# Retention stage of a two-layer diffusion step: order of loads, state products, masks and modulation pieces

## The chip, the cores and the metric

The kernel runs on one core of a Trainium2 chip. The metric is the device time of one execution in microseconds (us), the median of several runs. The engines are TensorE (PE, with its weight loads as PEld), VectorE (DVE), ScalarE (ACT), GpSimd (POOL) and SyncE (SP), which here issues the DMAs.

## What is computed

The reference is a trunk of two layers over 128 context tokens and 256 latent tokens of width 1024. Each layer has a modulated norm, one input projection, three mixers side by side (retention, differential attention, gated DeltaNet), a merge and an expert layer. The change lies in the retention mixer, here cut to its core (4 heads, keys of 128, values of 256, run forwards and backwards):

```python
def step(s, xs):
    qc, kc, vc = xs
    a = jnp.einsum('bhqd,bhkd->bhqk', qc, kc) * intra
    o = jnp.einsum('bhqk,bhkv->bhqv', a, vc) + jnp.einsum('bhqd,bhdv->bhqv', qc, s) * q_dec
    s = s * c_dec + jnp.einsum('bhkd,bhkv->bhdv', kc * k_dec, vc)
    return s, o

log_gamma = jax.nn.log_sigmoid(lw['ret_decay'].astype(F32))
o_ret = rmsnorm(or_f + flip(or_b), lw['ret_norm']).reshape(B, L, BRANCH_W) * jax.nn.silu(r_g)
mod = jax.nn.silu(cond) @ lw['w_mod'] + lw['b_mod']
```

The final context states (`s`, both directions) are an output, `new_state_ret`. The last line, the modulation, is needed by later stages of the layer; a third of it is worked out inside the retention stage to fill TensorE's gaps.

## The kernel before

The program loops twice over a row of stages (one per layer), each a block in which every engine has its own program; a stage begins when all engines have finished the one before. The stage here is `stage_retention`. Tokens are three tiles of 128 (one context, two latent), and the chunked scan of the reference is done as one masked product over all tokens plus a product with the old latent states `S0`.

Within the stage each engine works in the order in which its program is written, and semaphores tie them together:

- SP loads the decays `LG`, the norm's weights `NWR` and the old states `S0` (1 MB), all on the semaphore `loads`; then `sp_mod` loads the bias and the eight pieces of modulation weights (`MODW`, 1 MB each, two slots, `mod_used` frees a slot). Then it begins the load of 2 MB for the next stage (`begin_ahead`), stores the modulation rows, waits for `statecopy`, stores the new states (L720) and waits for it.
- TensorE transposes queries and keys (L836), makes the scores of head 0 (L844 to L846), three pieces (`pe_mod`, L436: sixteen matmuls into one bank), and then for each head: the next head's scores, one piece, and after the wait for `evacuated` of the head before, the inner product (masked scores times values, banks 6 and 7, L861 to L865) interleaved with the cross product (queries times `S0`, banks 0 and 1, L867). `out` signals both. Behind the heads come the eighth piece and the eight state products (L876).
- VectorE waits for all three loads (L772 follows), works out log gamma (`log1p_parts`, up to L779, signalled by `lg`), multiplies the gates `Zf` by the norm's weights (L782), adds three pieces (`dve_mod`, L447 and L448), applies the triangles to the decay tables (L786 to L788), makes the decayed keys `KD` with eight operations (L791), masks head 0 (L800 to L803), and then for each head: masks the next, adds one piece, evacuates the cross product (four operations, L818). Mean and norm follow (L669, L676, L680).
- ScalarE copies the transposes (L729), makes the exponentials of the tables (L736 to L739) and of the small decays `DEC` (L741), copies the inner product of each head (L754 to L756) once `out` has come, squares for the norm (L661), and copies the new states out of their banks at the end (L763).
- GpSimd has nothing to do in this stage. It works in the stages around it: L298 (a subtraction in the projection) and L1236 (in the DeltaNet's preparation, the multiplication of the gates by that mixer's norm weights) are its lines that are named below.

Of the kernel before, what the change touches and what calls it, by code (L numbers as in the profile page):

```python
# [11 lines left out]
ALU = mybir.AluOpType  # L12
ACT = mybir.ActivationFunctionType
# [132 lines left out]
def build(nc, I, O, debug=None):  # L146
    ctx = ExitStack()
    with ctx:
# [268 lines left out]
        def sp_mod(sp, s, l, col):  # L417

            sp.dma_start(MODR, I["b_mod"][l, col:col + 2 * D].partition_broadcast(2)).then_inc(s["mod_bias"], 16)
            for m in range(PIECES):  # L420
                if m >= 2:
                    sp.wait_ge(s["mod_used"], m - 1)
# [267 lines left out]
        def stage_retention(l, ahead):  # L690
            s = signals(MOD_SIGNALS + "loads chain squares mean root lgin lgexp lg tables transposed copied scores masked"
                           " out intra evacuated kd states statecopy stored ahead")
# [14 lines left out]
            scale = R_DK ** -0.5  # L707
            with nc.Block(no_gpsimd_drain=True) as block:
                @block.sync
                def _(sp):  # L710
                    sp.dma_start(LG, I["ret_decay"][l].rearrange("d h -> (d h)").partition_broadcast(P))\
                        .then_inc(s["loads"], 16)
                    sp.dma_start(NWR, I["ret_norm"][l].partition_broadcast(P)).then_inc(s["loads"], 16)
                    sp.dma_start(S0, I["state_ret"][0, l].rearrange("d h k v -> k (d h) v")).then_inc(s["loads"], 16)
                    sp_mod(sp, s, l, 2 * D)
                    sp.wait_ge(s["mod_used"], PIECES)
                    begin_ahead(sp, s, ahead)
                    sp_mod_store(sp, s, 2 * D)
                    sp.wait_ge(s["statecopy"], 4)
                    sp.dma_start(O["new_state_ret"][0, l].rearrange("d h k v -> k (d h) v"), ST).then_inc(s["stored"], 16)  # L720
                    sp.wait_ge(s["ahead"], 4 * 16)
                    sp.wait_ge(s["stored"], 16)

                @block.scalar
                def _(act):
# [7 lines left out]
                    act.wait_ge(s["lg"], 1)  # L733
                    for h in range(R_HEADS):
# [4 lines left out]
                        nc.scalar.activation(DT[:, h, 0, :], TRI[:, TRI_OFF_B, :], ACT.Exp, scale=b)  # L739
                    for g in range(8):  # L740
                        ins = nc.scalar.activation(DEC[:, g, :], POS[:, 0:6], ACT.Exp, scale=LG[:, g:g + 1])  # L741
                    ins.then_inc(s["tables"], 1)

# [7 lines left out]
                    for h in range(R_HEADS):  # L751
                        act.wait_ge(s["out"], h + 1)
# [8 lines left out]
                    for b in range(4):  # L761
# [5 lines left out]
                def _(dve):  # L767
# [15 lines left out]
                    for m in range(3):  # L783
                        dve_mod(dve, c, s, m, MP)
# [1935 lines left out]
```

## Time and profile before

| | us |
|---|---|
| median of 3 runs | 4495.28 (4492.65 to 4495.36) |
| the profiled execution | 4497.48 |
| its span on the core | 4495.7 |
| PE busy / DVE / ACT / POOL | 3880.3 / 2788.9 / 1543.5 / 1682.6 |
| mean granted TensorE clock (1.00 is full speed, 2.4 GHz) | 0.935 |

The page of the profile gives the busy time of each engine; it is an average over stages of very different kinds. The retention stage is best read from the timelines of its engines, which list the instructions in order of time, merged where they follow each other, with the idle time ahead of them and what ended it.

### The profile page before, as it was taken

The numbers are of one execution on the slowest core, as the hardware profiler recorded it, in microseconds if no ns is written. First come the engines' busy times: TensorE is split into PE (matmuls) and PEld (weight loads), VectorE is DVE, ScalarE is ACT, GpSimd is POOL, SyncE is SP. The second block draws the span as 40 slices with busy tenths as digits, with TensorE's granted clock in tenths as the row PEclk, the third lists the DMA queues.
The fourth block names the chain that finished last, engine by engine and source line by source line (L and its number), as shares of the span: only waits on it lengthen the run. The fifth ranks groups of instructions, "written<-read, shape, count | busy, mean of one in ns | idle before, by whom it ended". The sixth has DMA issues, their size and how long they took to land. (4 is left out here: it accounts for less than half of the span.)

```text
span 4495.7 us, 62373 instructions
## 1 busy us (share of the span) xinstructions
PE 3880.3 (86%) x21144; PEld 3302.5 (73%) x21144; DVE 2788.9 (62%) x5880; ACT 1543.5 (34%) x3122; POOL 1682.6 (37%) x1456
## 2 busy tenths in 40 slices
PE   5787878889799979999957869688897998799998
PEld 3565867778788868888635648577786887688876
DVE  3235754554378876669932357545543898776798
ACT  2335332324321372224423353323233214622244
POOL 2351534544334204345422505345443332133453
PEclk8899978999899999999978999799998999999999
DMA  6333311114339739999753333111153396499997
GB/s 214 118 131 105 124 39 44 51 52 171 117 109 349 268 131 358 353 360 367 299 198 123 122 117 112 39 44 57 52 180 109 138 348 242 161 359 354 359 370 273
DMA packets 334638, 844.71 MB, mean 188 GB/s; under 512 B 30636, under 2 KB 122876, under 8 KB 331772
## 3 DMA queue, kind: packets, MB, share of 16 engines
q1 hardware_dynamic: 258324, 555.91, 35.1%
q0 software_dynamic: 73728, 268.47, 15.9%
q10 hardware_dynamic: 2304, 16.78, 0.9%
q8 instruction: 152, 2.49, 0.2%
q14 instruction: 130, 1.06, 0.1%
HBM read 803.73 MB, written 37.32 MB: 187 GB/s over the span
## 5 line engine op out<-in xcount | busy, mean ns | idle before, releaser
L2312 PE MATMUL bank<-work,weight_ring 128*128 128x256 f32 x4096 | 905.1, 379 | 1.6 <-ACT gates_z L2412 1.6
L2312 PEld LDWEIGHTS bank<-work,weight_ring 128*128 128x128 f32 x4096 | 777.7, 190 | 110.8 <-issue 1.9
L298 POOL TENSOR_TENSOR weight_ring_low<-weight_ring,weights_high 128x512 fp32r<-128x512 f32 x384 | 513.1, 1340 | 764.2 <-ACT weights_high L269 763.7
L269 ACT ACTIVATE weights_high<-weight_ring 128x512 fp32r<-128x512 f32 x384 | 240.0, 631 | 514.7 <-PE bank L323 274.0
L2328 PE MATMUL bank<-expert_low,expert_gates_split 128*128 128x512 f32 x1024 | 401.2, 392 | 0.0
L322 PE MATMUL bank<-weights_high,h_features_high 128*128 128x512 f32 x672 | 268.4, 399 | 37.9 <-POOL weight_ring_low L298 24.7
L2390 ACT ACTIVATE expert_high<-weight_ring 128x1024 fp32r<-128x1024 f32 x128 | 134.5, 1052 | 387.4 <-DMA weight_ring<-in_peer_v_dram 378.2
L323 PE MATMUL bank<-weights_high,h_features_low 128*128 128x512 f32 x672 | 265.0, 394 | 0.0
L326 PE MATMUL bank<-weight_ring_low,h_features_high 128*128 128x512 f32 x672 | 264.9, 394 | 0.0
L2584 DVE TENSOR_TENSOR expert_gates_split<-work,expert_gates_split 128x256 fp32r<-128x256 f32 x256 | 108.8, 425 | 243.6 <-ACT expert_gates_split L2398 239.3
L339 PE MATMUL bank<-h_features_high,weights_high 128*128 128x384 f32 x640 | 219.6, 343 | 20.2 <-POOL weight_ring_low L298 10.1
L2327 PE MATMUL bank<-expert_high,expert_gates_split 128*128 128x512 f32 x512 | 216.1, 422 | 19.8 <-DVE expert_low L2578 15.2
L2328 PEld LDWEIGHTS bank<-expert_low,expert_gates_split 128*128 128x128 f32 x1024 | 193.7, 189 | 35.9
L2327 PE MATMUL bank<-h_features_high,expert_gates_split 128*128 128x512 f32 x512 | 214.3, 419 | 4.5 <-DVE expert_gates_split L2584 4.5
L340 PE MATMUL bank<-h_features_low,weights_high 128*128 128x384 f32 x640 | 217.1, 339 | 0.0
L343 PE MATMUL bank<-h_features_high,weight_ring_low 128*128 128x384 f32 x640 | 216.9, 339 | 0.0
L2381 ACT ACTIVATE work<-bank 128x512 f32<-128x512 f32 x128 | 75.3, 588 | 389.7 <-PE bank L2312 389.7
L2329 PE MATMUL bank<-expert_high,expert_gates_split 128*128 128x512 f32 x512 | 201.3, 393 | 0.0
L2329 PE MATMUL bank<-h_features_high,expert_gates_split 128*128 128x512 f32 x512 | 200.0, 391 | 0.0
L1966 POOL TENSOR_TENSOR merge_weights_low<-weight_ring,merge_weights_high 128x512 fp32r<-128x512 f32 x96 | 140.6, 1488 | 156.0 <-ACT merge_weights_high L1978 156.0
L2390 ACT ACTIVATE h_features_high<-weight_ring 128x1024 fp32r<-128x1024 f32 x128 | 134.6, 1052 | 186.6 <-DMA weight_ring<-in_peer_v_dram 185.8
L1209 DVE SCALAR_TENSOR_TENSOR work<-bank,work 128x125 f32<-128x125 f32 (+2 forms) x576 | 188.0, 410 | 0.0
(433 smaller groups left out, 9240.4 us busy)
## 6 DMA issues: line engine op xcount, KB each, us to landing
weight_ring<-in_peer_u_columns_dram SPq DMA_DIRECT2D x256, 512.0 KB, 6.4
weight_ring<-in_peer_v_dram SPq DMA_DIRECT2D x256, 512.0 KB, 6.0
weight_ring<-in_w_in_dram SPq DMA_DIRECT2D x160, 512.0 KB, 5.3
weight_ring<-in_w_mod_dram SPq DMA_DIRECT2D x32, 1024.0 KB, 5.3
weight_ring<-in_branch_blocks_dram SPq DMA_DIRECT2D x48, 512.0 KB, 3.7
weight_ring<-in_w_mod_dram SPq DMA_DIRECT2D x32, 512.0 KB, 6.2
weight_ring<-in_peer_wq_dram SPq DMA_DIRECT2D x32, 512.0 KB, 5.4
merged<-gate_matrix_rest SPq DMA_DIRECT2D x32, 512.0 KB, 9.3
```

Of the source, the lines that this page charges most:

```text
L269: nc.scalar.activation(WH[:, k % HIGHS, :], RW[:, j, k, :], ACT.Copy).then_inc(s["high"], 1)
L298: ops.tensor_tensor(RWL[:, j, k, :], RW[:, j, k, :], WH[:, k % HIGHS, :].bitcast(F32), ALU.subtract)\
L322: nc.tensor.matmul(PS[3 * j + t], xh[:, k, rows], WH[:, k % HIGHS, :], start=(k == 0), stop=False)
L323: mm = nc.tensor.matmul(PS[3 * j + t], xl[:, k, rows], WH[:, k % HIGHS, :], start=False, stop=False)
L326: mm = nc.tensor.matmul(PS[3 * j + t], xh[:, k, rows], RWL[:, j, k, :], start=False, stop=(k == KT - 1))
L339: nc.tensor.matmul(out, WH[:, k % HIGHS, cols], HTH[:, k, :], start=(k == 0), stop=False)
L340: mm = nc.tensor.matmul(out, WH[:, k % HIGHS, cols], HTL[:, k, :], start=False, stop=False)
L2312: mm = nc.tensor.matmul(PS[4 + p % 2][:, b * DENSE:(b + 1) * DENSE], UR[:, q % RB, k * P:(k + 1) * P], HTF[:, k, :], start=(k == 0), stop= ...
L2327: nc.tensor.matmul(out, wh, hi[:, cs], start=(n == 0), stop=False)
L2328: nc.tensor.matmul(out, wh, lo[:, cs], start=False, stop=False)
L2329: mm = nc.tensor.matmul(out, wl, hi[:, cs], start=False, stop=(n == N_KEYS - 1))
L2390: nc.scalar.activation(VHI[n % 4], UR[:, q % RB, :], ACT.Copy).then_inc(s["v_high"], 1)
```

## The change

- SP: the decays get a semaphore of their own. The norm's weights and `S0` are issued behind the first two pieces (`others` in `sp_mod`). The new states are stored ahead of the modulation rows.
- VectorE waits only for the decays. `L782` moves to GpSimd, which waits for `lg` and the two loads and signals `weighted`; VectorE waits for that ahead of the mean.
- ScalarE makes the small decays first (signal `decs`) and the tables behind them.
- VectorE makes the decayed keys with two operations behind piece 0; TensorE makes the eight state products right behind, into banks 2, 7, 0 and 1, and ScalarE copies them out ahead of the heads.
- Two pieces stand ahead of the masks instead of three; the heads take 2, 2, 1 and 1, and none is left behind them.
- The inner product of a head is made whole, signalled by `inner`, and waits for `intra` (ScalarE's copies of the head before), not for `evacuated`; the cross product follows and waits for `evacuated`.

```diff
-def sp_mod(sp, s, l, col):
+def sp_mod(sp, s, l, col, others=lambda: None):
...
     for m in range(PIECES):
+        if m == 2:
+            others()
         if m >= 2:
...
 def stage_retention(l, ahead):
-    s = signals(MOD_SIGNALS + "loads chain squares mean root lgin lgexp lg tables transposed copied scores masked"
-                   " out intra evacuated kd states statecopy stored ahead")
+    s = signals(MOD_SIGNALS + "decay loads chain squares mean root lgin lgexp lg decs tables transposed copied scores"
+                   " masked inner out intra evacuated kd states statecopy stored ahead weighted")
     QT = UP[:, 0:1536].rearrange("p (h n) -> p h n", h=R_HEADS)
...
     scale = R_DK ** -0.5
+    MODS_FIRST, MODS_AT = 2, (2, 2, 1, 1)
+    STATE_BANKS = (2, 7, 0, 1)
+
+    def mods(h):
+
+        return range(MODS_FIRST + sum(MODS_AT[:h]), MODS_FIRST + sum(MODS_AT[:h + 1]))
+
+    assert mods(R_HEADS - 1)[-1] == PIECES - 1
     with nc.Block(no_gpsimd_drain=True) as block:
...
         def _(sp):
+            def norm_and_states():
+                sp.dma_start(NWR, I["ret_norm"][l].partition_broadcast(P)).then_inc(s["loads"], 16)
+                sp.dma_start(S0, I["state_ret"][0, l].rearrange("d h k v -> k (d h) v")).then_inc(s["loads"], 16)
+
             sp.dma_start(LG, I["ret_decay"][l].rearrange("d h -> (d h)").partition_broadcast(P))\
-                .then_inc(s["loads"], 16)
-            sp.dma_start(NWR, I["ret_norm"][l].partition_broadcast(P)).then_inc(s["loads"], 16)
-            sp.dma_start(S0, I["state_ret"][0, l].rearrange("d h k v -> k (d h) v")).then_inc(s["loads"], 16)
-            sp_mod(sp, s, l, 2 * D)
+                .then_inc(s["decay"], 16)
+            sp_mod(sp, s, l, 2 * D, norm_and_states)
             sp.wait_ge(s["mod_used"], PIECES)
             begin_ahead(sp, s, ahead)
-            sp_mod_store(sp, s, 2 * D)
             sp.wait_ge(s["statecopy"], 4)
             sp.dma_start(O["new_state_ret"][0, l].rearrange("d h k v -> k (d h) v"), ST).then_inc(s["stored"], 16)
+            sp_mod_store(sp, s, 2 * D)
             sp.wait_ge(s["ahead"], 4 * 16)
             sp.wait_ge(s["stored"], 16)
+
+        @block.gpsimd
+        def _(pool):
+            pool.wait_ge(s["lg"], 1)
+            pool.wait_ge(s["loads"], 2 * 16)
+            zg = Zf.rearrange("p (g n) -> p g n", n=R_DV)
+            nc.gpsimd.tensor_tensor(zg, zg, bc(NWR, TILES * R_HEADS), ALU.mult).then_inc(s["weighted"], 1)
...
             act.wait_ge(s["lg"], 1)
+            for g in range(8):
+                ins = nc.scalar.activation(DEC[:, g, :], POS[:, 0:6], ACT.Exp, scale=LG[:, g:g + 1])
+            ins.then_inc(s["decs"], 1)
             for h in range(R_HEADS):
...
                 nc.scalar.activation(E2[:, h, :], TRI[:, TRI_NEG, :], ACT.Exp, scale=b)
-                nc.scalar.activation(DT[:, h, 0, :], TRI[:, TRI_OFF_B, :], ACT.Exp, scale=b)
-            for g in range(8):
-                ins = nc.scalar.activation(DEC[:, g, :], POS[:, 0:6], ACT.Exp, scale=LG[:, g:g + 1])
+                ins = nc.scalar.activation(DT[:, h, 0, :], TRI[:, TRI_OFF_B, :], ACT.Exp, scale=b)
             ins.then_inc(s["tables"], 1)
+            for b in range(4):
+                act.wait_ge(s["states"], b + 1)
+                nc.scalar.activation(ST[:, 2 * b:2 * b + 2, :], PS[STATE_BANKS[b]].rearrange("p (g n) -> p g n", g=2),
+                                     ACT.Copy).then_inc(s["statecopy"], 1)
...
             for h in range(R_HEADS):
-                act.wait_ge(s["out"], h + 1)
+                act.wait_ge(s["inner"], h + 1)
                 hs = slice(h * R_DV, (h + 1) * R_DV)
...
             act_head_root(act, s, R_DV, COLS, range(TILES), 0)
-            for b in range(4):
-                act.wait_ge(s["states"], b + 1)
-                nc.scalar.activation(ST[:, 2 * b:2 * b + 2, :], PS[2 + b].rearrange("p (g n) -> p g n", g=2),
-                                     ACT.Copy).then_inc(s["statecopy"], 1)
...
-            dve.wait_ge(s["loads"], 3 * 16)
+            dve.wait_ge(s["decay"], 16)
             c.mark(nc.vector.tensor_scalar(LS, LG, -1.0, None, ALU.mult))
...
-            zg = Zf.rearrange("p (g n) -> p g n", n=R_DV)
-            c.mark(nc.vector.tensor_tensor(zg, zg, bc(NWR, TILES * R_HEADS), ALU.mult))
-            for m in range(3):
+            dve_mod(dve, c, s, 0, MP)
+            dve.wait_ge(s["decs"], 1)
+            for d in range(2):
+                ins = nc.vector.tensor_tensor(KD[:, d * R_HEADS:(d + 1) * R_HEADS, :],
+                                              PRJ[:, 0, 512:1024].rearrange("p (h n) -> p h n", h=R_HEADS),
+                                              bl(DEC[:, d * R_HEADS:(d + 1) * R_HEADS, POS_KF + d], P), ALU.mult)
+            ins.then_inc(s["kd"], 1)
+            for m in range(1, MODS_FIRST):
                 dve_mod(dve, c, s, m, MP)
...
             c.link(nc.vector.tensor_tensor(DT[:, :, 1, :], DT[:, :, 1, :], E2, ALU.add))
-            for g in range(8):
-                d, h = divmod(g, R_HEADS)
-                ins = nc.vector.tensor_scalar(KD[:, g, :], PRJ[:, 0, 512 + h * P:512 + (h + 1) * P],
-                                              DEC[:, g, POS_KF + d:POS_KF + d + 1], None, ALU.mult)
-            ins.then_inc(s["kd"], 1)
-
             def mask(h):
...
                     mask(h + 1)
-                dve_mod(dve, c, s, 3 + h, MP)
+                for m in mods(h):
+                    dve_mod(dve, c, s, m, MP)
                 dve.wait_ge(s["out"], h + 1)
...
                 dve.sem_inc(s["evacuated"], 1)
-            for m in range(3 + R_HEADS, PIECES):
-                dve_mod(dve, c, s, m, MP)
+            dve.wait_ge(s["weighted"], 1)
             dve_head_mean(dve, s, R_DV, COLS, range(TILES), TILES * R_HEADS)
...
             scores(0)
-            for m in range(3):
+            pe_mod(pe, s, 0, MP)
+            pe.wait_ge(s["kd"], 1)
+            for g in range(8):
+                h = g % R_HEADS
+                mm = nc.tensor.matmul(PS[STATE_BANKS[g // 2]][:, (g % 2) * 256:(g % 2) * 256 + 256], KD[:, g, :],
+                                      PRJ[:, 0, 1024 + h * R_DV:1024 + (h + 1) * R_DV], start=True, stop=True)
+                if g % 2:
+                    mm.then_inc(s["states"], 1)
+            for m in range(1, MODS_FIRST):
                 pe_mod(pe, s, m, MP)
...
                     scores(h + 1)
-                pe_mod(pe, s, 3 + h, MP)
-                if h >= 1:
-                    pe.wait_ge(s["evacuated"], h)
+                for m in mods(h):
+                    pe_mod(pe, s, m, MP)
+                if h == 0:
+                    pe.wait_ge(s["statecopy"], 4)
+                else:
+                    pe.wait_ge(s["intra"], h)
                 a = AT[:, h % 2, :]
...
                     nc.tensor.matmul(dst, a[:, 128 + n * P:256 + n * P], v[1], start=True, stop=False)
-                    nc.tensor.matmul(dst, a[:, 384 + n * P:512 + n * P], v[2], start=False, stop=True)
+                    mm = nc.tensor.matmul(dst, a[:, 384 + n * P:512 + n * P], v[2], start=False, stop=True)
+                mm.then_inc(s["inner"], 1)
+                if h == 0:
+                    pe.wait_ge(s["loads"], 2 * 16)
+                else:
+                    pe.wait_ge(s["evacuated"], h)
+                for n, t in enumerate(LATENT):
                     for d in range(2):
...
                 mm.then_inc(s["out"], 1)
-            for m in range(3 + R_HEADS, PIECES):
-                pe_mod(pe, s, m, MP)
-            pe.wait_ge(s["mod_added"], PIECES)
-            pe.wait_ge(s["kd"], 1)
-            for g in range(8):
-                h = g % R_HEADS
-                mm = nc.tensor.matmul(PS[2 + g // 2][:, (g % 2) * 256:(g % 2) * 256 + 256], KD[:, g, :],
-                                      PRJ[:, 0, 1024 + h * R_DV:1024 + (h + 1) * R_DV], start=True, stop=True)
-                if g % 2:
-                    mm.then_inc(s["states"], 1)
...
     s = signals(MOD_SIGNALS + "loads chain squares mean root transposed copied lamsum lamexp scores maxes exps"
```

## Rows read from the trace of the kernel before

**Rows 1.** The page: busy time, share of the span, instructions of each engine
```profile
PE 3880.3 (86%) x21144; PEld 3302.5 (73%) x21144; DVE 2788.9 (62%) x5880; ACT 1543.5 (34%) x3122; POOL 1682.6 (37%) x1456
```

**Rows 2.** Timeline of SP's queue, first pass: start us, us, engine, line, operation
```profile
177.30 0.38 SPq L714 DMA_DIRECT2D weight_ring<-in_state_ret_dram  x1
...
238.90 2.04 SPq L243 DMA_DIRECT2D weight_ring<-in_w_in_dram  x4
...
254.10 21.18 SPq L238 DMA_DIRECT2D weight_ring<-in_w_in_dram  x5
```

**Rows 3.** By tile, both passes: decay load and state store: duration ns, first and last start
```profile
L711 SPq DMA_DIRECT2D small<-in_ret_decay_dram x2: 346/346/346, 176.2 to 2419.1; - x2
...
L720 SPq DMA_DIRECT2D out_new_state_ret_dram<-weight_ring x2: 402/409/416, 248.7 to 2491.3; - x2
...
DMA to landing us min/median/max: 4.5/4.5/4.5
```

**Rows 4.** Timeline of TensorE: start us, us, what, idle before and its releaser
```profile
188.00 1.89 PE L436 MATMUL bank<-weight_ring,conditions 128*2 128x256 f32 x16 [6.73 <-DMA weight_ring<-in_w_mod_dram]
...
207.51 0.77 PE L844 MATMUL bank<-work 128*128 128x128 f32 x2 [6.58 <-DVE work L803]
...
209.91 1.88 PE L436 MATMUL bank<-weight_ring,conditions 128*2 128x256 f32 x16
...
226.39 0.70 PE L861 MATMUL bank<-work 128*128 128x256 f32 x2 [0.92 <-DVEq L822]
...
230.47 1.04 PE L436 MATMUL bank<-weight_ring,conditions 128*2 128x256 f32 x16
...
242.50 5.41 PE L876 MATMUL bank<-work 128*128 128x256 f32 x16 [3.85 <-DVE gdn_states L448]
```

**Rows 5.** Timeline of VectorE, same columns
```profile
184.97 0.17 DVE L772 TENSOR_SCALAR small<-small 128x8 f32<-128x8 f32 x1 [69.03 <-DMA weight_ring<-in_state_ret_dram]
...
190.02 3.35 DVE L782 TENSOR_TENSOR gates_z<-gates_z,small 128x3072 f32<-128x3072 f32 x1
193.29 1.30 DVE L447 TENSOR_TENSOR gdn_states<-gdn_states,bank 2x256 f32<-2x256 f32 x3
...
202.69 0.67 DVE L786 TENSOR_TENSOR work<-work,triangles 128x512 f32<-128x512 f32 x1
...
224.49 1.79 DVE L818 SCALAR_TENSOR_TENSOR merged<-bank,small,merged 128x256 f32<-128x256 f32 x4 [2.51 <-ACT merged L756]
...
228.69 0.42 DVE L448 TENSOR_TENSOR gdn_states<-gdn_states,bank 2x256 f32<-2x256 f32 x1
...
238.75 1.79 DVE L818 SCALAR_TENSOR_TENSOR merged<-bank,small,merged 128x256 f32<-128x256 f32 x4 [3.44 <-ACT merged L756]
...
243.75 4.84 DVE L680 SCALAR_TENSOR_TENSOR merged<-merged,small,gates_z 128x256 f32<-128x256 f32 x12
```

**Rows 6.** Timeline of ScalarE, same columns
```profile
179.89 1.28 ACT L732 ACT_TABLE_LOAD   x1
185.38 0.21 ACT L732 ACTIVATE small<-small 128x8 f32<-128x8 f32 x1 [4.21 <-DVE small L774]
...
194.83 1.61 ACT L741 ACTIVATE small<-positions,small 128x6 f32<-128x6 f32 x8
```

**Rows 7.** Stretches: window, length, busy time and count by engine, clock, DMA share, GB/s
```profile
190.00:190.50 0.50, 0.00 (x0) 0.00 (x0) 0.50 (x2) 0.36 (x2) 0.00 (x0) 0.50 0.09 29
...
216.00:238.00 22.00, 18.15 (x124) 13.04 (x126) 11.95 (x30) 5.46 (x23) 0.00 (x0) 1.00 0.33 108
```

**Rows 8.** Timelines in later stages where GpSimd and VectorE work side by side
```profile
623.24 6.67 POOL L1236 TENSOR_TENSOR gates_z<-gates_z,small 128x3072 f32<-128x3072 f32 x1 [25.13 <-DMA small<-in_gdn_norm_dram]
623.44 6.52 DVE L1310 TENSOR_SCALAR weight_ring<-weight_ring 128x48 f32<-128x48 f32 x1
...
694.21 1.93 POOL L1476 TENSOR_TENSOR weight_ring<-weight_ring,layer_tables 128x256 f32<-128x256 f32 x2
695.58 0.69 DVE L1722 TENSOR_TENSOR weight_ring<-weight_ring,bank 128x512 f32<-128x512 f32 x1
```

## The prediction, made before the changed kernel was run

> **What bounds the kernel now.** I read the page first: no engine is full over the span [rows 1], so the question is what ends last inside the one stage that the diff touches. The starts of the decay load and of the state store place that stage twice, at 176.2 to 254.1 us and again from 2419.1 [rows 2, 3]; the second pass repeats the first, so all that follows is worked out for the first and counted twice. Every stage is closed by a barrier, so what the stage loses in length the kernel loses.
>
> Inside it the timelines of the engines show three things. First, VectorE stands still until 184.97, because one wait covers three loads and the last of them is the 1 MB of old states [rows 5], although ScalarE had its table by 181.2 [rows 6]. Secondly, one head takes 7.13 us (evacuations at 224.49 and 238.75 are two heads apart [rows 5]), and it is a closed ring: nine matmuls of 4.0 us (226.39 to 230.47 [rows 4]), then the three copies of ScalarE, some 1.2 us, then the evacuation of 1.79 us [rows 5]. Thirdly, the tail: VectorE finishes at 243.75 + 4.84 = 248.6 [rows 5], but the state store is issued only at 248.7, lands 4.5 us later at 253.2 [rows 3], and the next stage issues its first load at 254.10 [rows 2]. So the store's wait ends last.
>
> **Decays alone.** The decay load has 4 KB; even at the 4.5 us of a whole megabyte [rows 3] it is there by 180.8, before the table (179.89 + 1.28 = 181.2 [rows 6]). From ScalarE's exponential (185.38) to the end of the log chain (190.02, where L782 starts) are 4.64 us [rows 5, 6]; the same chain now ends at 181.2 + 4.6 = 185.9. The eight small exponentials (1.61 us [rows 6]) come first, so the key decays are ready at 187.6.
>
> **Piece 0 and the weighted keys.** Piece 0 takes the third issue slot, 177.30, which the states had. They landed at 184.97 from it with 2 MB behind them; one MB alone takes 4.5 [rows 2, 3, 5]. So 181.8 to 185.0, and I take 184.3, near the row with the same company. TensorE's sixteen matmuls take 1.04 us at the high clock level (2.4 GHz) and 1.89 at the low one [rows 4]: done at 186.1 (185.3 to 186.9). VectorE adds it in 1.30 + 0.42 and gaps, 1.75 [rows 5]: 187.9. The new key product is two operations of 128x512, the form of L786 at 0.67 [rows 5]: 189.3. L782 (3.35 us [rows 5]) has left VectorE.
>
> **States, piece 1, masks.** The eight state matmuls took 5.41 us at a mixed clock [rows 4]; the bounds are 3.6 (eight ninths of a head's 4.0, at the high level) and 7.2 (twice that). TensorE comes from little work, as at 242.50, so I take 5.6: 195.0. Piece 1 then costs 1.04 to 1.89 on TensorE and 1.85 on VectorE: 198.0. ScalarE's copies of the states fall in here, where it waits for nothing else. The three table operations (3 x 0.67) and the first mask (the step from 224.49 to the last add at 228.69 less 1.79, 1.30 and a gap is 0.9 [rows 5]) end at 200.95. Before, the masks were there at 207.5 [rows 4], so this is 6.5 us early.
>
> **Head 0.** It now carries two pieces. Scores 2.4 (207.51 to 209.91 [rows 4]) to 203.5; piece 2 1.88 to 205.4; its add 1.85 to 207.3; piece 3 1.04 to 1.88; then nine matmuls, 4.0 at the high level and up to 8.0 at the low. The head's products end at T0 = 212.3 if the clock has risen by then, 217.3 if it never does before T0. Before, it rose during the same nine matmuls, after some 5 us of work from 207.5 on. Work now starts at 201.0 but is broken by 1.9 us for the add. I take 213.0. Before, T0 was 217.2 (238.75 less three periods and 0.2 [rows 5]) less the 1.2 of the copies, 216.1.
>
> **Heads 1 to 3.** With the inner product signalled alone, its copies run beside the cross product (four of nine matmuls, 1.75; the inner five are 2.2), and the next inner product doesn't wait for the evacuation. Head 1: scores to T0+1.05, piece 4 to 2.2; VectorE evacuates head 0 from 0.2 to 2.0, masks to 3.1, adds piece 4 to 4.8; only then piece 5 to 5.95 (all pieces share one bank), inner to 8.2, cross to 9.95. Head 2 has one piece: 1.05 + 1.15 + 2.25 + 1.75 = 6.2, and everything of VectorE is in time (evacuation 2.0, mask 3.1, add 4.8). Head 3 has a piece and no scores: 5.15. Sum 21.3, about the 21.4 of before (3 x 7.13 [rows 5]): the ring was shortened by 1.2 us a head, but two more pieces, 4.8 us in head 1 with the wait, were put in. T3 = 234.3, the last evacuation starts at 234.5 against 238.75 [rows 5]: 4.25 us early. From there to the last product of the norm were 248.59 - 238.75 = 9.84 us; the eighth add that stood in between was hidden by ScalarE's squares and table, so it stays 9.84: 244.35.
>
> **The end.** The store now leaves early, behind the 2 MB for the next stage. TensorE frees the last piece at T0 + 9.95 + 6.2 + 1.15 = 230.3 (before 238.9 [rows 2]). Three MB at no better than the 4.5 us that one takes alone [rows 3] land by 243.9, before 244.35, so VectorE closes the stage. Before, 0.9 us lay between landing and next issue; from a computing engine I take 0.6, bounds 0.5 and 0.9. Next stage: 245.0 instead of 254.1. **Gain 9.1 us a pass, 18.2 in all**: span 4495.7 to 4477.5, the profiled execution 4497.48 to 4479.3, and, as it lay 2.2 above the median of the runs, a median of 4495.3 - 18.2 = 4477.1.
>
> **What is added on GpSimd.** The multiplication L782 goes there. The same form (128x3072) took GpSimd 6.67 us in L1236 [rows 8]. It waits for the decays (185.9) and the states, which are now last of 3.3 MB. Before, the flow of as much had ebbed to 29 GB/s in the half microsecond from 190.0 [rows 7], so the start is 189.8 to 191 and the end 196.5 to 197.7. The norm needs it at 237: cover of 40 us. But while L1236 ran, a small 128x48 operation of VectorE took 6.52 us [rows 8], so the two stand in each other's way; L1722, which reads a bank, took only 0.69 beside GpSimd's work [rows 8], and the pieces' adds are of that kind. The key products end at 189.3, the table operations begin at 198.0: both just clear. The Trainium skill (SBUF — State Buffer, Who interferes with whom) says that a VectorE instruction with two SBUF inputs and a GpSimd instruction that reads SBUF exclude each other for a whole instruction, first come first served. By that rule, which the L1236 row bears out, the forecast hangs on the order at 189; the sum above is made with the good order.
>
> **Rivals.**
> (a) *GpSimd goes first.* If the states land before 188.6, the second key product waits until GpSimd is done, 188.6 + 6.7, and masks and all behind move by about 6.6 us: gain 2.5 a pass, 5 in all, 4490. For it: a distance of only a microsecond. Against it: the states are last in the queue, and the flow ended at 190. Chance 0.10.
> (b) *The clock rises late in head 0.* T0 at 216 to 217: gain 5 to 6 a pass, 4484. For it: the broken work. Chance 0.12.
> (c) *The early store closes the stage.* It would have to land after 244.35; at 246 the gain is 7.5 a pass, 4480. Chance 0.06.
> (d) *More than forecast*: states at 3.6 us and pieces at 1.04, 2 us more a pass, 4473. Chance 0.08.
> (e) *Slower*: the clock stays at its low level in the whole head loop, since pieces of little work and waits of 2.7 us stand between the products. Doubling TensorE's parts (T0 = 217.3; heads 14.7, 12.3 and 9.8, as the adds then hide) gives T3 = 254.0, next stage 264.6, 10.5 us worse a pass, 4516. It decides from about 9 us lost a pass, some half of the loop. Against it: before, the granted clock read 1.00 from 216 to 238 with waits of 2 us in each head [rows 4, 7]. Chance 0.02.
>
> **How the numbers follow.** The forecast, 4477 (4474 to 4480 by itself), has 0.62. The range takes in (a) to (d): 4472 to 4490. A difference of 0.2%, 9 us, is about what a measurement of this kernel can tell: faster by more 0.87, within it 0.11 (nearly all (a)), slower 0.02.
>
> **What would show it.** In the new trace: the log chain starts by 181.3 and ends by 186; key products over before GpSimd's multiplication starts; state matmuls from 189.4; first mask at 201; the last evacuation at 234.5; the store issued near 232.6 and landed before the norm ends; the stage 68.8 us long instead of 77.9. A key or table operation of several microseconds would show (a); matmul pieces of 1.89 us behind 206, (b); a stage that ends on a DMA, (c). The prediction is wrong as a whole if the stage still ends on the store.

## The result and the profile after

The median went from 4495.44 to 4487.47 us (20 runs of each). The ratio is 0.9981 with a 95% interval of 0.9975 to 0.9987, which is 8.5 us (5.8 to 11.2); the medians themselves are 8.0 us apart. A second set of runs gave 0.9979 (0.9971 to 0.9988). 18.2 us were forecast.

The page, against [rows 1]:

```profile
span 4483.5 us, 62363 instructions
...
PE 3888.1 (87%) x21144; PEld 3309.5 (74%) x21144; DVE 2778.3 (62%) x5866; ACT 1544.1 (34%) x3122; POOL 1694.9 (38%) x1458
```

Of the 12.2 us that the span is shorter, 10.6 lie where the change was made: the stage took 72.14 and 72.74 us in its two passes instead of 77.86 and 77.57. The other 1.6 us lie outside it and were not followed up. The two profiled executions are further apart than the medians, since the one of before lay 2.0 us above its median and this one 2.2 below. The first pass starts 1.46 us later than before (177.70 against 176.24). SP's queue, against [rows 2]:

```profile
177.70 0.34 SPq L725 DMA_DIRECT2D small<-in_ret_decay_dram  x1
...
181.44 0.37 SPq L723 DMA_DIRECT2D weight_ring<-in_state_ret_dram  x1
...
235.20 2.04 SPq L243 DMA_DIRECT2D weight_ring<-in_w_in_dram  x4
237.34 0.44 SPq L731 DMA_DIRECT2D out_new_state_ret_dram<-weight_ring  x1
...
249.84 2.08 SPq L238 DMA_DIRECT2D weight_ring<-in_w_in_dram  x4
```

The store is out at 237.34 and no longer last: it landed 9.5 us later in one pass and 10.6 in the other, so between 246.8 and 247.9 here, and the norm ended at 249.1. VectorE, against [rows 5]:

```profile
182.89 0.17 DVE L796 TENSOR_SCALAR small<-small 128x8 f32<-128x8 f32 x1 [2.28 <-ACT small L751]
...
187.27 1.30 DVE L449 TENSOR_TENSOR gdn_states<-gdn_states,bank 2x256 f32<-2x256 f32 x3
...
189.05 1.29 DVE L804 TENSOR_TENSOR work<-work,small 128x512 f32<-128x512 f32 x2
196.67 1.31 DVE L449 TENSOR_TENSOR gdn_states<-gdn_states,bank 2x256 f32<-2x256 f32 x3 [6.32 <-PE bank L438]
...
198.36 0.67 DVE L811 TENSOR_TENSOR work<-work,triangles 128x512 f32<-128x512 f32 x1
...
216.01 1.78 DVE L838 SCALAR_TENSOR_TENSOR merged<-bank,small,merged 128x256 f32<-128x256 f32 x4 [4.54 <-PE bank L903]
...
227.66 1.79 DVE L838 SCALAR_TENSOR_TENSOR merged<-bank,small,merged 128x256 f32<-128x256 f32 x4 [3.17 <-PE bank L903]
...
244.27 4.84 DVE L682 SCALAR_TENSOR_TENSOR merged<-merged,small,gates_z 128x256 f32<-128x256 f32 x12
```

Up to the first table operation, L811, it runs as forecast. Then the evacuations of heads 0 and 1 are 11.65 us apart, not 9.95. TensorE shows why, against [rows 4]:

```profile
195.56 1.05 PE L438 MATMUL bank<-weight_ring,conditions 128*2 128x256 f32 x16
201.50 0.77 PE L863 MATMUL bank<-work 128*128 128x128 f32 x2 [4.89 <-DVE work L822]
...
203.90 1.88 PE L438 MATMUL bank<-weight_ring,conditions 128*2 128x256 f32 x16
207.76 1.89 PE L438 MATMUL bank<-weight_ring,conditions 128*2 128x256 f32 x16 [1.97 <-DVE gdn_states L450]
...
216.99 1.05 PE L438 MATMUL bank<-weight_ring,conditions 128*2 128x256 f32 x16
220.78 1.89 PE L438 MATMUL bank<-weight_ring,conditions 128*2 128x256 f32 x16 [2.74 <-DVE gdn_states L450]
```

The same sixteen matmuls of a piece take 1.05 or 1.89 us. The granted clock in stretches (third column from the right, against [rows 7]):

```profile
200.00:213.00 13.00, 9.39 (x46) 5.04 (x47) 5.58 (x15) 0.00 (x0) 0.00 (x0) 0.51 0.48 151
216.00:220.00 4.00, 2.04 (x22) 0.93 (x21) 3.67 (x10) 0.00 (x0) 0.00 (x0) 1.00 0.13 31
220.00:224.00 4.00, 3.08 (x19) 1.47 (x20) 1.79 (x5) 0.00 (x0) 0.00 (x0) 0.60 0.68 232
```

Nearly all of head 0 ran at the low level (1.2 GHz), and it came back in head 1, right behind the wait for the add of piece 4.

This first pass is not the usual one. In the second, the clock rose during piece 2, was low again for the inner product of head 0, and head 1 was at the low level for longer:

```profile
2435.18 1.44 PE L438 MATMUL bank<-weight_ring,conditions 128*2 128x256 f32 x16
2438.61 1.12 PE L438 MATMUL bank<-weight_ring,conditions 128*2 128x256 f32 x16 [1.99 <-DVE gdn_states L450]
...
2450.27 1.89 PE L438 MATMUL bank<-weight_ring,conditions 128*2 128x256 f32 x16 [2.75 <-DVE gdn_states L450]
```

Stretches of the inner product of head 0 and of piece 5 in that pass:

```profile
2440.00:2442.00 2.00, 2.00 (x5) 1.64 (x6) 1.43 (x4) 0.00 (x0) 0.00 (x0) 0.50 0.93 298
...
2450.00:2454.00 4.00, 3.59 (x20) 1.87 (x21) 1.78 (x5) 0.00 (x0) 0.00 (x0) 0.50 0.65 218
```

In the second pass and in both of a_again, the same kernel run again, head 0 took 13.8 to 14.0 us from the first mask to the evacuation and head 1 13.1; in the first pass they took 15.6 and 11.65.

GpSimd had its multiplication just clear of VectorE's table operation at 198.36, which it missed by 0.27 us (by 0.53 in the second pass):

```profile
191.40 6.69 POOL L741 TENSOR_TENSOR gates_z<-gates_z,small 128x3072 f32<-128x3072 f32 x1 [21.21 <-DMA weight_ring<-in_state_ret_dram]
```

### The profile page after: what moved, and what is told of

Its sections match the earlier page's. It is cut to its first block and busy times, and to the rows that moved or that the text cites. A ratio compares the mean times of both kernels' runs of the same rounds, so it can differ in the third digit from the quotient of the medians.

```text
span 4483.5 us, 62363 instructions
## 1 busy us (share of the span) xinstructions
PE 3888.1 (87%) x21144; PEld 3309.5 (74%) x21144; DVE 2778.3 (62%) x5866; ACT 1544.1 (34%) x3122; POOL 1694.9 (38%) x1458
## 5 line engine op out<-in xcount | busy, mean ns | idle before, releaser
L339 PE MATMUL bank<-h_features_high,weights_high 128*128 128x384 f32 x640 | 219.4, 343 | 20.2 <-POOL weight_ring_low L298 10.1
L322 PEld LDWEIGHTS bank<-weights_high,h_features_high 128*128 128x128 f32 x672 | 128.1, 191 | 84.1 <-POOL weight_ring_low L298 52.3
```

Of the source, the lines that this page charges most:

```text
L322: nc.tensor.matmul(PS[3 * j + t], xh[:, k, rows], WH[:, k % HIGHS, :], start=(k == 0), stop=False)
L339: nc.tensor.matmul(out, WH[:, k % HIGHS, cols], HTH[:, k, :], start=(k == 0), stop=False)
```

## The experiments

All change the retention stage alone (x_banks and b_order also `pe_mod`, in a way that only this stage uses) and are compared with the changed kernel; a_again is the changed kernel itself. The table is read from the timelines of SP and VectorE: the length of the stage in its two passes, and from its start the first mask and the start of the evacuation of each head (first pass). The last column is the median and the ratio to the kernel before; where no ratio stands, it is the time of the one profiled execution, which says little by itself, as single executions of the changed kernel lie up to 16 us apart.

| run | stage, both passes | first mask | evacuations | us, ratio |
|---|---|---|---|---|
| before | 77.86, 77.57 | 30.2 | 41.1 48.3 55.4 62.5 | 4495.4 |
| changed | 72.14, 72.74 | 22.7 | 38.3 50.0 56.3 61.6 | 4487.5, 0.9981 |
| a_again | 73.18, 72.88 | 24.0 | 37.9 51.0 57.4 62.6 | 4484.3, 0.9979 |
| f_all | 67.09, 67.38 | 23.8 | 34.6 44.9 51.3 56.5 | 4470.0, 0.9942 |
| f_pre | 66.94, 66.74 | 23.8 | 34.6 44.8 51.1 56.4 | 4474.2 |
| f_gap | 70.36, 70.19 | 23.9 | 37.9 48.2 54.5 59.8 | 4476.0 |
| x_banks | 66.03, 67.72 | 24.0 | 34.7 43.9 50.2 55.5 | 4470.8, 0.9941 |
| e_norm_early | 77.46, 74.54 | 28.5 | 42.3 55.3 61.6 66.9 | 4490.9 |
| u_states | 70.16, 69.43 | 22.0 | 36.2 46.3 52.7 58.0 | 4483.2, 0.9975 |
| u_pieces | 72.31, 72.28 | 27.2 | 36.9 43.2 49.6 61.7 | 4478.9 |
| u_inner | 79.56, 79.12 | 24.2 | 39.3 53.0 60.2 69.0 | 4500.1 |
| u_decay | 76.92, 76.30 | 28.1 | 41.8 54.7 61.1 66.3 | 4496.7 |
| u_gates | 73.54, 73.38 | 24.1 | 38.2 51.4 57.7 63.0 | 4482.8, 0.9977 |
| b_order | 58.55, 60.34 | 18.1 | 27.2 36.4 42.7 48.0 | 4455.4, 0.9916 |

**Is it the clock? f_all, f_pre, f_gap.** Matmuls without use fill TensorE's gaps. The waits for the masks and for the adds all stay; the fillers write bank 2, so TensorE waits for the copies of the states ahead of them.

```diff
+def spin(n):
+    for _ in range(n):
+        nc.tensor.matmul(PS[2][:, 0:256], ID, TRI[:, 0:2, :].rearrange("p a n -> p (a n)"), start=True, stop=True)
...
+pe.wait_ge(s["statecopy"], 4)
+spin(11)                       # f_all, f_pre: ahead of the heads
 for h in range(R_HEADS):
...
     for m in mods(h):
+        if m == 3:
+            pe.wait_ge(s["statecopy"], 4)
+            spin(4)            # f_all, f_pre
+        if m == 5:
+            spin(6)            # f_all, f_gap
         pe_mod(pe, s, m, MP)
```

> The changed kernel with matmuls that do no work for the result (identity times a table, 128x256, into bank 2, which nobody reads any more) put into three gaps of TensorE: 11 ahead of the heads, 4 between pieces 2 and 3, 6 between pieces 4 and 5. No wait moves. Clock theory (the time missing against the forecast is TensorE at its low level in heads 0 and 1): the scores, both pieces and the inner product of head 0 run at the high level, some 4 to 5 us off head 0, and 1.7 us off head 1; the stage falls from 72.1 us to 65.5 to 67 us, the kernel by 10 to 13 us against the changed kernel. Rival (the waits for the adds alone cost the time): stage 72.1 to 72.6, kernel unchanged.

> Only the fillers ahead of the heads and between pieces 2 and 3 (11 and 4), none in head 1. Clock theory: head 0 gets 4 to 5 us shorter, head 1 keeps its stretch at the low level (1.7 us) unless the clock stays up by itself; stage 67 to 68.5 us. Rival (waits alone): 72.1 or a little more.

> Only the six fillers in the gap of head 1 between pieces 4 and 5. Clock theory: piece 5 takes 1.05 instead of 1.89 us, the inner product 2.2 to 2.9 less its extra 0.9, so 1.7 us off the stage: 70.4 us. Rival (waits alone): 72.1.

f_all gave 67.1 and 67.4 us, 5.1 and 5.4 less than the changed kernel, and 4470.0 us. TensorE of f_all:

```profile
199.34 0.39 PE L863 MATMUL bank<-work 128*128 128x128 f32 x2
...
200.52 1.05 PE L438 MATMUL bank<-weight_ring,conditions 128*2 128x256 f32 x16
201.70 1.99 PE L870 MATMUL bank<-triangles 128*128 128x256 f32 x8
203.62 1.05 PE L438 MATMUL bank<-weight_ring,conditions 128*2 128x256 f32 x16
```

Between the pieces lies the same wait, only filled, and everything is at the high level. f_gap took 1.8 and 2.6 us off (70.4, 70.2): its piece 5 took 1.04 us in both passes, and head 1 10.3 us instead of 11.65 and 13.05, while head 0 took 13.9, as in the usual pass. f_pre took all of it off without the fillers in head 1. There the gap was as long, and the clock stayed up:

```profile
210.20 1.04 PE L438 MATMUL bank<-weight_ring,conditions 128*2 128x256 f32 x16
213.99 1.05 PE L438 MATMUL bank<-weight_ring,conditions 128*2 128x256 f32 x16 [2.75 <-DVE gdn_states L450]
```

So a wait of 2.75 us can bring the low level and need not; below, the level stayed up behind 1.77 us in x_banks and fell behind 2.08 there and behind 2.90 in u_pieces. What decides between them is open. The rival, that the waits alone cost the time, is refuted: they are all still there in f_all.

**x_banks.** The odd pieces from 3 on get a bank of their own, so that the waits go. Piece 3 waits for the copies of the states instead, which frees that bank.

```diff
+MP2 = lambda j: PS[2][32 * j:32 * j + 2, 0:PIECE]
+MB = lambda m: MP2 if m % 2 and m >= 3 else MP
...
-    pe.wait_ge(s["mod_added"], m)
+    pe.wait_ge(s["mod_added"], m - 1)     # from piece 3 on
...
-pe_mod(pe, s, m, MP)
+pe_mod(pe, s, m, MB(m), True)
...
-dve_mod(dve, c, s, m, MP)
+dve_mod(dve, c, s, m, MB(m))
```

> The changed kernel with pieces 3, 5 and 7 in bank 2 (free since the states were copied), so that a piece waits only for the add of the piece before the last. Both theories expect a gain: the waits of 1.97 and 2.74 us between the pieces of heads 0 and 1 go. Rival (waits alone): 4.7 us off the stage, 67.4 us. Clock theory: the gap was also what kept or brought the low level, so 1.7 us more in head 1 and 1 to 2.5 us more in head 0: 63 to 65 us, unless the piece loads are then late. Kernel 13 to 18 us below the changed kernel by the clock theory, 9 by the rival.

66.0 and 67.7 us, 4470.8 us. Head 0 was over 3.6 us earlier in the first pass (evacuation at 34.7 instead of 38.3) and 3.0 in the second, but in head 1 the piece now waits for its weights instead, as its load can only start when a slot is freed. In the second pass the low level came back behind that wait, in the first it did not:

```profile
214.14 1.05 PE L440 MATMUL bank<-weight_ring,conditions 128*2 128x256 f32 x16 [1.77 <-DMA weight_ring<-in_w_mod_dram]
...
2443.46 1.89 PE L440 MATMUL bank<-weight_ring,conditions 128*2 128x256 f32 x16 [2.08 <-DMA weight_ring<-in_w_mod_dram]
```

That is the whole difference of 1.7 us between its passes. The 63 to 65 us of the clock theory were missed, for the reason that it had set apart: the load of the pieces is the new bound of head 1. This run does not tell the theories apart, since the 67.4 of the rival lies between its passes; f_all does.

**e_norm_early: does GpSimd exclude VectorE?** That is, does an operation of one not begin before one of the other has ended? GpSimd's multiplication here starts with the end of the log chain.

```diff
 sp.dma_start(LG, ...).then_inc(s["decay"], 16)
+sp.dma_start(NWR, I["ret_norm"][l].partition_broadcast(P)).then_inc(s["nwr"], 16)
...
-    pool.wait_ge(s["loads"], 2 * 16)
+    pool.wait_ge(s["nwr"], 16)
```

> The changed kernel with the 128 KB of norm weights loaded right behind the decays and GpSimd's multiplication waiting only for them and the log chain, no longer for the old states: it starts at the end of the log chain (about 187.4) instead of 191.4 and so stands beside the key products (189.05 to 190.35). Theory of exclusion (rival (a) of the prediction): the key products wait until GpSimd is done, 194.1, the state matmuls begin at 195.5 instead of 190.4, and the stage is about 5 us longer, 77 us. Rival (the two share without loss, or the key products are only slower by half): key products over by 191 to 191.5, stage 72.1 to 73.

It does. GpSimd started at 185.35, and the two key products, which take 1.29 us in the changed kernel, took 6.20:

```profile
185.19 1.30 DVE L449 TENSOR_TENSOR gdn_states<-gdn_states,bank 2x256 f32<-2x256 f32 x3
186.52 0.42 DVE L450 TENSOR_TENSOR gdn_states<-gdn_states,bank 2x256 f32<-2x256 f32 x1
186.96 6.20 DVE L804 TENSOR_TENSOR work<-work,small 128x512 f32<-128x512 f32 x2
...
185.35 6.67 POOL L741 TENSOR_TENSOR gates_z<-gates_z,small 128x3072 f32<-128x3072 f32 x1 [17.25 <-DVE small L799]
```

The four adds of piece 0, which read a bank, stood beside the same multiplication at their usual 1.30 and 0.42. The first mask came 5.8 and 4.4 us late. The stage was 77.5 us in the first pass and 74.5 in the second, where the clock stayed up in head 1: piece 5 took 1.04 us behind the same wait of 2.75 us, and the head 10.1 us instead of 13.0.

**u_states: are the early states a gain?** Products, copies and store at the end again, in banks that are free there.

```diff
-STATE_BANKS = (2, 7, 0, 1)
+STATE_BANKS = (2, 4, 5, 3)
...
-pe.wait_ge(s["kd"], 1)                    # ahead of piece 1, with the eight products
...
         mm.then_inc(s["out"], 1)
+pe.wait_ge(s["mod_added"], PIECES)
+pe.wait_ge(s["kd"], 1)                    # and the eight products
...
     act_head_root(act, s, R_DV, COLS, range(TILES), 0)
+for b in range(4):                        # the copies, from ahead of the heads
```

> The state products, their copies and the store put back to the end of the stage (banks 2, 4, 5, 3), all else as in the changed kernel. Theory that the early states are what gains (the store no longer ends the stage): the stage gets longer, 74 to 77 us. Theory that they cost as much ahead of the masks as they save at the end: the masks come some 5 us earlier (196.5 instead of 201.3), the products end 5 us earlier, and states, copies and store then take 5.2 + 1 + 4.5 us behind them: 68 to 71 us.

70.2 and 69.4 us: the stage is 2.0 and 3.3 us shorter than with early states, although it ends on the store again. And it met the exclusion too: with no states ahead of them the table operations came while GpSimd was still at work, and the first took 4.61 us instead of 0.67 (5.39 in the second pass).

```profile
192.06 4.61 DVE L811 TENSOR_TENSOR work<-work,triangles 128x512 f32<-128x512 f32 x1 [0.83 <-ACT work L761]
...
189.46 6.66 POOL L741 TENSOR_TENSOR gates_z<-gates_z,small 128x3072 f32<-128x3072 f32 x1 [20.93 <-DMA weight_ring<-in_state_ret_dram]
```

The parts of the stage say where the difference lies. The first mask came 0.7 and 0.9 us earlier than in the changed kernel, the end behind the last evacuation took 1.6 us more, and the heads took 2.9 and 4.0 us less. The last is TensorE's clock: piece 5 took 1.04 us in both passes, behind the same wait of 2.74 us, and head 1 10.1 us instead of 11.65 and 13.05. Whether the late states caused that, or chance did as in the second pass of e_norm_early, is open. So what is shown is that the early states save 1.6 us at the end and cost 0.7 to 0.9 ahead of the masks, the exclusion having eaten 3.9 and 4.7 us of what the late ones would have gained there. The medians don't tell the two kernels apart (4483.2 and 4487.5, ratio 0.9975 with 0.9963 to 0.9987), and the profiled execution was the second fastest of its ten; that late states are a gain is not shown.

**u_pieces.** Three pieces ahead of the masks, and the last head gets two.

```diff
-MODS_FIRST, MODS_AT = 2, (2, 2, 1, 1)
+MODS_FIRST, MODS_AT = 3, (1, 1, 1, 2)
```

> Three pieces ahead of the masks and 1, 1, 1, 2 in the heads. Clock theory: the first mask comes 3 us later, head 0 and head 1 lose a piece with its wait (3.9 us, and 4.6 with the low clock), the last head gets one (3.8 us): stage 70 to 71 us, and no low level after head 0. Rival (each piece costs the same wherever it stands): 72.1.

72.3 us in both passes, the rival's total, but not because a piece costs the same everywhere: against the first pass of the changed kernel the mask comes 4.5 us later, heads 0 and 1 are 5.9 and 5.3 shorter, and head 3 is 6.9 longer (49.6 to 61.7), with the low level behind its wait of 2.90 us. The clock theory had no low level there, and missed. Of these two placings neither is the better.

**u_inner.** The inner product is not signalled alone any more.

```diff
-pe.wait_ge(s["intra"], h)
+pe.wait_ge(s["evacuated"], h)
...
-mm.then_inc(s["inner"], 1)
...
-pe.wait_ge(s["evacuated"], h)            # ahead of the cross product
...
-act.wait_ge(s["inner"], h + 1)
+act.wait_ge(s["out"], h + 1)
```

> The inner product is no longer signalled alone: it waits for the evacuation of the head before, and ScalarE copies only after the cross product. By the forecast's terms the copies (1.1 us) come back into every head, and in heads 2 and 3 the wait for the evacuation (about 1 and 1 to 2 us) ahead of the inner product too: 4 to 7 us more a stage, 76 to 79 us. If single signalling was worth nothing: 72.1.

79.6 and 79.1 us, 6.6 more than the mean of the changed kernel's four passes (72.7) and a little above the 76 to 79 expected. Heads 2 and 3 take 7.1 and 8.8 us instead of 6.35 and 5.26. Of the parts that were undone, the single signal is the one that gains most.

**u_decay.** The old order of the loads and the old wait of VectorE.

```diff
+sp.dma_start(NWR, I["ret_norm"][l].partition_broadcast(P)).then_inc(s["loads"], 16)
+sp.dma_start(S0, I["state_ret"][0, l].rearrange("d h k v -> k (d h) v")).then_inc(s["loads"], 16)
-sp_mod(sp, s, l, 2 * D, norm_and_states)
+sp_mod(sp, s, l, 2 * D)
...
 dve.wait_ge(s["decay"], 16)
+dve.wait_ge(s["loads"], 2 * 16)
...
+pool.wait_ge(s["kd"], 1)
```

> The first part of the change undone in the changed kernel: the norm weights and old states are issued ahead of the pieces and VectorE waits for them again (GpSimd waits for the key products, so that it excludes none of them). By the forecast's first step the log chain ends 4 us later and everything up to the first mask with it: first mask at 27 us, stage 76 to 77 us. If that start was covered by the wait for piece 0 or for the tables anyway: 72 to 73 us. GpSimd's multiplication may then meet the table operations; that would show as one of them at several us and cost up to 3 us more.

76.9 and 76.3 us, 3.9 more than that mean, the first mask at 28.1. GpSimd ended before the table operations came. The log chain ended 4.6 us later than in the changed kernel. Piece 0, behind the states in the queue, came 5.8 us later too, but was done 0.3 us before the chain, so the chain set the start. The first step of the forecast holds. Undone one by one, the single signal and the loads are worth 10.5 us of the stage, where the whole change gave 5.3 and the fillers of f_all another 5.2; that these parts simply add up was not tried.

**u_gates.** The multiplication back on VectorE, behind the key products.

```diff
 ins.then_inc(s["kd"], 1)
+dve.wait_ge(s["loads"], 2 * 16)
+c.mark(nc.vector.tensor_tensor(zg, zg, bc(NWR, TILES * R_HEADS), ALU.mult))
```

> The gates' multiplication back on VectorE, behind the key products and after the loads, where VectorE of the changed kernel waits 6.3 us for piece 1 (190.35 to 196.67); GpSimd does nothing in the stage. Theory that the move to GpSimd gained its 3.35 us: stage 75 to 76.5 us. Theory that the new order hides it on either engine: the multiplication stands at 191.4 to 194.8, ahead of piece 1, and the stage is the changed kernel's, 72 to 73.2 us.

73.5 and 73.4 us, against 72.1 and 72.7 in the changed kernel's first profile and 73.2 and 72.9 in a_again. The stage is not the 75 to 76.5 us of the first theory, so the move to GpSimd gains at most some tenths in this order: VectorE has the time, and on GpSimd the multiplication runs beside operations that it may exclude.

**a_again and b_order.** The changed kernel again, and what the experiments point to put together (b_order): two banks, piece 1 ahead of the state products, and GpSimd held back until the first mask.

```diff
-pe_mod(pe, s, 0, MP)
+for m in range(MODS_FIRST):
+    pe_mod(pe, s, m, MP)
 pe.wait_ge(s["kd"], 1)
...
 pool.wait_ge(s["loads"], 2 * 16)
+pool.wait_ge(s["masked"], 1)
```

> The changed kernel again, beside the next one on the same chip. If the stage explains the whole difference, it lies 2 x 5.5 = 10 to 12 us below the kernel before (two stages of 72 us instead of 78), 4483 to 4486 where the kernel before has 4495; if its clock varies from one execution to the next, its runs spread more than those with the fillers did (5.6 us over five).

> The changed kernel with three things more: pieces 3, 5 and 7 in bank 2; piece 1 ahead of the state products on TensorE, where it waits anyway, so that the masks come while the state products run; GpSimd's multiplication waits for the first mask, so that it stands beside operations of VectorE that read a bank. Clock theory and exclusion together: first mask about 5 us earlier than in the changed kernel (18 to 19 us into the stage), no gap of TensorE before the heads and so the high level from the state products on, stage 56 to 60 us, kernel 24 to 30 us below the changed kernel. If the clock does not stay up, head 0 is 4 us longer; if the piece loads come late (a wait for weights in head 1), 2 to 4 us.

a_again took 4484.3 us, as expected. b_order took 58.6 and 60.3 us a stage and 4455.4 us, ratio 0.9916 (0.9903 to 0.9929): four times the gain of the change. How much each of its three edits gives was not separated. The masks are made while the state products run, and TensorE goes from these into head 0 without a gap and at the high level:

```profile
188.92 5.77 PE L879 MATMUL bank<-work 128*128 128x256 f32 x16
194.60 0.46 PE L868 MATMUL bank<-work 128*128 128x128 f32 x2
...
195.85 1.04 PE L440 MATMUL bank<-weight_ring,conditions 128*2 128x256 f32 x16
...
206.41 1.04 PE L440 MATMUL bank<-weight_ring,conditions 128*2 128x256 f32 x16 [1.83 <-DMA weight_ring<-in_w_mod_dram]
```

What is left in head 1 is the wait for weights; in the second pass, where it was 2.10 us, the low level came back with the piece behind it, and the head took 11.0 us instead of 9.2. The stages account for the totals: the changed kernel in a_again has 146.1 us in both, b_order 118.9, a difference of 27.2 where the medians have 28.9.

## Why the prediction was wrong, and where it was right

It forecast a gain of 18.2 us, 9.1 a pass; the stage gave 5.7 and 4.8, and the runs 8.5. The sign was right, and so was that VectorE and no longer the store ends the stage. The steps that failed are the times of TensorE's matmuls in head 0 and head 1. That the measured 4487.5 lies inside the stated range of 4472 to 4490 is no merit of the sum: the range reached so far up for rival (a), which did not happen. By its own steps (times from the stage's start; the forecast's by its own start at 176.24):

- *Decays alone*: right. Exponential at 4.95 (forecast 4.96), log chain over at 9.7 (9.7). u_decay shows it, with the order of the loads, to be worth 3.9 us.
- *Piece 0 and the weighted keys*: right in sum. The piece came earlier than I took it (182.6 on the clock of before, not 184.3) and at the high level, so the chain alone set the start; keys over at 12.6 (13.1).
- *States, piece 1, masks*: first mask began at 22.7 and 23.7 (23.8). The bound of 3.6 to 7.2 for the products held: 5.2 and 6.2.
- *Head 0*: this failed. From the first mask to the evacuation I had 13.2 us; it took 15.6 and 13.8. I chose T0 = 213.0 as if the clock rose soon after the first work and then stayed up. In the first pass it stood at 0.51 over 13 us; in the second it rose in piece 2 and was at 0.50 again from the end of piece 3 on, which had waited 1.99 us. Rival (b) named this mechanism, but not its size: on the forecast's clock T0 came at 214.4 and 213.6, not at 216 to 217.
- *Heads 1 to 3*: head 1 failed, and it is the larger miss in three of the four passes of this kernel. I had 9.95 us, all at the high level, in spite of 2.7 us of waiting between its pieces; it took 11.65 and 13.05. The low level in it cost 1.7 to 3.1 us, in a head for which rival (b) priced nothing; rival (e) had it, over all heads, at a chance of 0.02. The argument against it, in (e), was a misreading: that the clock had stayed up "with waits of 2 us in each head". Before, only one of the three waits ahead of an inner product was 2 us long; the others, among them the one of [rows 4], were half of that, and none was as long as 2.7:

```profile
219.26 0.70 PE L861 MATMUL bank<-work 128*128 128x256 f32 x2 [0.94 <-DVEq L822]
...
233.52 0.70 PE L861 MATMUL bank<-work 128*128 128x256 f32 x2 [2.00 <-DVEq L822]
```

  Heads 2 and 3 were right (11.6 in both passes; 11.35), and so was the point that two added pieces eat what the shortened ring gives: even in f_all, at the high level, heads 1 to 3 took 21.9 us, where they took 21.4 before.
- *The end*: right. 9.84 us from the last evacuation to the end of the norm, to the hundredth; 0.73 to the next stage (0.65); VectorE closes it, the store 1.2 to 2.3 us ahead of the norm's end. The store was issued at 235.9 on the clock of before, not near 232.6, as TensorE freed the last piece late.
- *GpSimd*: its start (13.7, forecast 13.6 to 14.8) and its 6.69 us were right, and so was the order of which rival (a) depended. Its distance to the table operations, 0.27 us, lay at the short end of what the forecast had (0.3 to 1.5); e_norm_early shows that (a) would have cost about 5 us. The row of L1310 that I took as bearing out the rule on two inputs does not do so: it is a TENSOR_SCALAR with one tile as its input. It shows that the two engines hold each other up; the rule itself is shown by L804 and L811.

The errors sum to the miss: in the first pass -1.1 at the masks, +2.4 in head 0, +1.7 in head 1, +0.3 behind, +0.1 at the end are 3.4 of the 3.4 missing; in the second -0.1, +0.6, +3.1, +0.3, +0.1, 4.0 of 4.0. The early mask of the first pass is an error the other way, which hid 1.1 us of what the heads missed. f_all and f_gap, which leave the waits for masks and adds as they are, show that these terms are TensorE's clock: with the fillers the stage is 67.1 to 67.4, better than the forecast's 68.8. The first pass of f_all has a mask 1.1 us later than that of the changed kernel and still ends 5.1 us earlier.

So the path was right and two terms of the sum were mis-sized, for one reason: matmul times taken from rows at the high level, for a stretch in which the change itself made TensorE wait. What exactly makes the clock fall behind one such wait and not behind another stays open. The 1.00 of [rows 7] was a property of the order of before.

The Trainium skill (TensorE: Matmul & The Clock Gate, HAM oscillation — how this bites in real kernels) describes kernels whose bursts of matmuls are parted by waits and start each burst throttled. The trace agrees for head 0, which starts at the low level behind 4.89 us of waiting, and for the piece at 220.78, behind 2.74; f_pre shows a wait of 2.75 us without it. The Trainium skill's rule of exclusion (SBUF — State Buffer, Who interferes with whom) is what e_norm_early and u_states show, at 4.9 and 3.9 us, for operations with both inputs in SBUF; that an operation with at most one input there is spared agrees with the adds of 1.30 and 0.42 us.

## What to carry to other kernels

Where a change moves or adds waits of TensorE, price its matmuls at both levels, stretch by stretch; a few matmuls without use in the gaps show in one run how much of a stage is clock, and work that has to be done anyway, as the state products of b_order, is the better filling. A wait that rows show to be harmless speaks only for waits as long, in an order as they stood. Work moved to GpSimd is only free while VectorE is not at an operation of the kind that it holds up; here that was two inputs in SBUF, held up by 4.9 us in e_norm_early, while adds that read a bank ran as ever.

## What was not expected

That the store no longer ends the stage is worth only 1.6 us at its end (u_states), and that run's stage was even 2 to 3 us shorter, by TensorE's clock in the heads. An equal wait of TensorE, 2.75 us, left the clock up in one run and down in another. And the kernels in which most of the low stretches were gone scattered less: five runs each of f_all and b_order lay within 5.6 and 6.1 us, the twelve of a_again within 15. But the ten of u_states, whose profile has no low stretch in head 1, lay within 18.4. The numbers of runs differ, and that the clock is the cause of the scatter was not tried.
